# VectorE block turns and a DRAM scratch for x columns 512-1023 at three borders, with split K loops on TensorE

## The chip, the cores and the metric

One core of one Trainium2 chip runs the whole program. The metric is the device time of one execution in microseconds (us), median of several runs; lower is better. TensorE (PE) multiplies matrices into PSUM banks of 128 x 512 float32, VectorE (DVE) and ScalarE (ACT) do everything elementwise, GpSimd (POOL) does a few small powers, and SyncE (SP) issues nearly all DMAs, in the order of its queue.

## The reference, cut to what matters

A trunk of two layers on x of 256 tokens and 1024 columns, float32. `@` is a matrix product.

```python
x = x + moba_mixer(rms_norm(x, g), w_qkv, ..., w_o)        # layer 0
x = x + sqrelu_mlp(rms_norm(x, g), w1, w2)
x = x + retention_mixer(rms_norm(x, g), w_in, w_out)       # layer 1
x = x + sqrelu_mlp(rms_norm(x, g), w1, w2)

def sqrelu_mlp(h, w1, w2):        # w1: 1024 x 4096, w2: 4096 x 1024
    return square(relu(h @ w1)) @ w2
```

`w_in` is 1024 x 6144 (q, k, v and a gate), `w_out` is 2048 x 1024.

## The kernel before

**Number form.** Every float32 operand is split into a rounded part `hi` and the rest `lo`; a product is hi*hi + hi*lo + lo*hi. A weight chunk is 1 MB. It goes through a ring of four slots (`raw`, `hi`, `lo`): SP loads it to `raw` (`load`), ScalarE makes `hi`, VectorE makes `lo` (both in functions called `split`), TensorE multiplies and counts `used`. `split_ahead(g, s)` splits the chunk three places ahead of chunk (g, s). `load` waits until VectorE has made `lo` of the chunk that sat in the slot before.

**Two forms of product.** The token form (`token_chunk`, L539 to L541) has tokens on the PSUM partitions and adds into x. The feature form (`wide_feature_form`, L635 and L638) has features on the partitions: a chunk gives 256 features, as two PSUM banks, each over eight K tiles of 128 x columns. For one K tile and one bank it issues a matmul of 512 columns (weight hi by both halves of h) and one of 256 (weight lo by h hi); this text calls the two a pair. A chunk is 16 pairs. Chunks take banks `acc[0:2]` and `acc[2:4]` in turn, and TensorE waits on `acc_free` until VectorE has read the banks that the chunk two before left.

**The three borders.** Where a token form ends and a feature form begins, x has to be turned from tokens-on-partitions to columns-on-partitions and scaled by a gain to give `hT_hi` and `hT_lo` (together `h_both`). The row scale 1/rms is applied later. There are three such places: w_o of layer 0 to w1 of layer 0 (border 1, norm 1), w2 of layer 0 to the q and k columns of w_in (border 2, norm 2), and w_out to w1 of layer 1 (border 3, norm 3). x is updated in four pieces (`update_x`, L1243 or L1245): columns 0-511 of token tiles 0 and 1, and columns 512-1023 of token tiles 0 and 1. The last of the four can start only when the token form has ended.

**How x is turned before the change.** (a) TensorE: `transpose_x` (L649) transposes 128 x 128 pieces into `scr`; ScalarE (`norm_hi`, L815) and VectorE (`norm_lo`, L1055) make hT from it. So it is for all columns at border 1, and for columns 512-1023 (K tiles 4 to 7) at borders 2 and 3. (b) VectorE and a DRAM scratch, for columns 0-511 at borders 2 and 3: `turn_blocks` (L1062) transposes 32 x 32 blocks into `stage_b`, SP writes them with eight DMAs of 64 KB (L369) to `x_rows`, and reads them back with two DMAs of 256 KB, one for each token tile (L373), into `stage_a`; the read of a tile waits for that tile's four writes. `half_hi` (L822) and `half_lo` (L1070) make hT from that.

**Behind a border.** In w1, VectorE and ScalarE go through a body for every chunk: ScalarE copies a part of the banks to `stage_a` (L945) and makes hi of the next chunk, VectorE adds (L1270), frees the banks, squares (L1273), makes lo of a chunk (L1046) and the rest of the activation (L1278). For q and k the same place has the copy L968, the add L1317, three more passes for rope (L1321 to L1325), and lo of a chunk (L1046). Each engine runs its queue strictly in the order written, and semaphores tie them together.

## Time and profile before

| | us |
|---|---|
| median of 3 runs | 663.09 |
| lowest and highest | 661.23 and 663.13 |
| the profiled execution, device time | 662.9 |
| its span, first to last instruction | 661.1 |
| PE busy | 655.7 (99%) |
| DVE busy | 430.3 (65%) |
| ACT busy | 332.4 (50%) |

The profile is one execution. Its page gives for each engine the busy time, and for groups of instructions what ended the idle time ahead of them. The chain of work that ended last runs through TensorE for 99% of the span, so what counts is what TensorE issues and where it stands still. Device time is 1.8 us more than the span.

### The profile page before, as it was taken

Reading aid. Unit: us, or ns where it says so; the run is one execution under the profiler, and the core shown is the slowest. Engines: PE = TensorE matmul, PEld = TensorE weight load, DVE = VectorE, ACT = ScalarE, POOL = GpSimd, SP = SyncE. Lnnn points to the kernel's source line nnn. Section 1 sums busy time; section 2 is a strip of 40 time slices with the busy share of each in tenths; the row PEclk is TensorE's granted clock in tenths of the full one; section 3 lists DMA queues with packets and bytes.
Section 4 is the critical chain, followed back from the end, with each engine's and each line's share of the span. In section 5 each row is a group of like instructions: output and inputs, shape, how many; then the busy total and the mean of one; then the engine's idle time right before and its main releaser. Section 6 shows DMA issues by size and latency. Waiting matters only on the chain.

```text
span 661.1 us, 8673 instructions
## 1 busy us (share of the span) xinstructions
PE 655.7 (99%) x3248; PEld 553.4 (84%) x3248; DVE 430.3 (65%) x481; ACT 332.4 (50%) x435; POOL 26.8 (4%) x29
## 2 busy tenths in 40 slices
PE   8999999999999999999999999999999999999998
PEld 7888888888888888888888888888888888888887
DVE  6798656877776445549984765765588777744531
ACT  7777664655554333454445555554465555533320
POOL 0163000000000000000000000000000000000000
PEclk9999999999999999999999999999999999999999
DMA  9965457766555657554655657649847655565500
GB/s 325 389 220 190 128 152 246 202 188 188 187 189 192 192 192 257 194 183 154 225 192 193 191 161 276 197 149 288 234 148 216 193 193 183 191 208 195 187 1 32
DMA packets 90766, 129.30 MB, mean 196 GB/s; under 512 B 3312, under 2 KB 50928, under 8 KB 90736
## 3 DMA queue, kind: packets, MB, share of 16 engines
q1 hardware_dynamic: 90448, 127.58, 59.6%
q0 software_dynamic: 288, 1.31, 0.5%
q8 instruction: 20, 0.33, 0.2%
q14 instruction: 10, 0.08, 0.0%
HBM read 124.68 MB, written 4.19 MB: 195 GB/s over the span
## 4 chain that ended last, share of the span: by engine, by line
PE 99%; DVE 0%; issue 0%; DVEq 0%
PE acc L635 23%; PE acc L539 19%; PE acc L541 19%; PE acc L540 19%; PE acc L638 11%; PE acc L586 1%; PE acc L583 1%; PE acc L592 1%; PE acc L658 1%; PE scr L541 1%; PE scr L540 1%; PE scr L539 1%; PE scr L671 1%; PE scr L682 1%; PE scr L703 1%; PE scr L766 1%
## 5 line engine op out<-in xcount | busy, mean ns | idle before, releaser
L1046 DVE TENSOR_TENSOR lo<-raw,hi 128x2048 fp32r<-128x2048 f32 x108 | 247.1, 2288 | 109.6 <-ACT hi L806 109.5
L806 ACT ACTIVATE hi<-raw 128x2048 fp32r<-128x2048 f32 x108 | 207.0, 1918 | 139.4 <-PE acc L541 137.4
L635 PE MATMUL acc<-h_both,hi 128*128 128x512 f32 x640 | 224.0, 396 | 0.0
L638 PE MATMUL acc<-h_both,lo 128*128 128x256 f32 x640 | 178.3, 279 | 0.0
L635 PEld LDWEIGHTS acc<-h_both,hi 128*128 128x128 f32 x640 | 120.1, 188 | 28.5
L638 PEld LDWEIGHTS acc<-h_both,lo 128*128 128x128 f32 x640 | 120.5, 188 | 0.0
L539 PE MATMUL acc<-hi,aT_hi 128*128 128x512 f32 x252 | 98.1, 389 | 0.0
L541 PE MATMUL acc<-hi,aT_lo 128*128 128x512 f32 x252 | 98.0, 389 | 0.0
L540 PE MATMUL acc<-lo,aT_hi 128*128 128x512 f32 x252 | 98.0, 389 | 0.0
L539 PE MATMUL acc<-hi,h_both 128*128 128x512 f32 x208 | 83.4, 401 | 0.0
L541 PE MATMUL acc<-hi,h_both 128*128 128x512 f32 x208 | 81.2, 390 | 0.0
L540 PE MATMUL acc<-lo,h_both 128*128 128x512 f32 x208 | 81.0, 389 | 0.0
L945 ACT COPY stage_a<-acc 128x512 f32<-128x512 f32 x32 | 18.7, 585 | 75.2 <-PE acc L638 75.2
L541 PEld LDWEIGHTS acc<-hi,aT_lo 128*128 128x128 f32 x252 | 47.3, 188 | 9.9
L540 PEld LDWEIGHTS acc<-lo,aT_hi 128*128 128x128 f32 x252 | 47.3, 188 | 9.8
L539 PEld LDWEIGHTS acc<-hi,aT_hi 128*128 128x128 f32 x252 | 47.3, 188 | 9.7
L541 PEld LDWEIGHTS acc<-hi,h_both 128*128 128x128 f32 x208 | 39.0, 188 | 8.5
L540 PEld LDWEIGHTS acc<-lo,h_both 128*128 128x128 f32 x208 | 39.1, 188 | 7.7
L539 PEld LDWEIGHTS acc<-hi,h_both 128*128 128x128 f32 x208 | 39.1, 188 | 7.7
L1270 DVE TENSOR_TENSOR stage_a<-acc,stage_a 128x512 f32<-128x512 f32 x32 | 22.1, 691 | 24.4 <-ACT stage_a L945 24.4
L1273 DVE SCALAR_TENSOR_TENSOR stage_a<-stage_a 128x512 f32<-128x512 f32 x32 | 22.2, 693 | 4.7 <-DVE stage_a L1270 0.6
L541 PE MATMUL acc<-hi,zT_lo 128*128 128x512 f32 x64 | 24.9, 389 | 0.0
(132 smaller groups left out, 582.5 us busy)
## 6 DMA issues: line engine op xcount, KB each, us to landing
raw<-in_mlp_w SPq DMA_DIRECT2D x64, 1024.0 KB, 5.4
raw<-in_r_w_in SPq DMA_DIRECT2D x24, 1024.0 KB, 5.1
raw<-in_a_w_qkv SPq DMA_DIRECT2D x8, 1024.0 KB, 9.8
raw<-in_r_w_out SPq DMA_DIRECT2D x8, 1024.0 KB, 5.2
raw<-in_a_w_qkv SPq DMA_DIRECT2D x16, 256.0 KB, 6.1
raw<-in_a_w_o SPq DMA_DIRECT2D x4, 1024.0 KB, 5.0
z_rows<-stage_a SPq DMA_DIRECT2D x32, 64.0 KB, 1.8
stage_b<-z_rows SPq DMA_DIRECT2D x8, 256.0 KB, 2.8
```

The costliest lines, as they stand in the source:

```text
L539: nc.tensor.matmul(dst, a_hi, b_hi, start=first, stop=False)
L540: nc.tensor.matmul(dst, a_hi, b_lo, start=False, stop=False)
L541: return nc.tensor.matmul(dst, a_lo, b_hi, start=False, stop=last)
L583: nc.tensor.matmul(acc[:, t, :], hT_hi[:, k, tokens[t]], w_hi, start=k == 0, stop=False)
L586: nc.tensor.matmul(acc[:, t, :], hT_lo[:, k, tokens[t]], w_hi, start=False, stop=False)
L635: nc.tensor.matmul(bank, feat_view(hi, s)[:, kt, o * P:(o + 1) * P], h_both[:, kt, :, :].rearrange("p b t -> p (b t)"), start=kt == 0, sto ...
L638: m = nc.tensor.matmul(bank[:, 0:SEQ], feat_view(lo, s)[:, kt, o * P:(o + 1) * P], hT_hi[:, kt, :], start=False, stop=kt == KD - 1)
L806: nc.scalar.activation(hi[:, s, :], raw[:, s, :], ACT.Copy).then_inc(hi_ready, 1)
L945: nc.scalar.copy(sq, pair).then_inc(cross_ready, 1)
L1046: nc.vector.tensor_tensor(lo[:, s, :], raw[:, s, :], hi[:, s, :].bitcast(F32), ALU.subtract).then_inc(lo_ready, 1)
L1270: nc.vector.tensor_tensor(sq, pair, sq, ALU.add).then_inc(dv.sem, 1)
L1273: nc.vector.scalar_tensor_tensor(sq, sq, 0.0, sq, ALU.max, ALU.mult).then_inc(sq_ready, 1)
```

## The change

Columns 512-1023 of x are now turned at all three borders by way (b); way (a) is left for columns 0-511 at border 1 alone. There are five turns by way (b) in place of two, and `x_rows` has five parts. 24 of the 32 TensorE transposes go.

TensorE starts the first three feature chunks of a border with K tiles 0 to 3 alone (`first_features`), in six banks: `acc[0:4]` and `scr[0:2]`. Then it goes through the same three chunks with K tiles 4 to 7. The fourth chunk is a normal `wide_feature_form`; it takes `acc[2:4]`, the banks of the second chunk.

```diff
-            def wide_feature_form(g, s, bank0, hT_need=None):
+            def feature_products(bank, s, o, kt):
+                nc.tensor.matmul(bank, feat_view(hi, s)[:, kt, o * P:(o + 1) * P],
+                                 h_both[:, kt, :, :].rearrange("p b t -> p (b t)"),
+                                 start=kt == 0, stop=False)
+                return nc.tensor.matmul(bank[:, 0:SEQ], feat_view(lo, s)[:, kt, o * P:(o + 1) * P],
+                                        hT_hi[:, kt, :], start=False, stop=kt == KD - 1)
+            def wide_feature_form(g, s, bank0):
                 chunk_in(g, s)
                 pe.wait_ge(acc_free, bank0 + 2)
...
+            def first_features(g, bank0, norm):
+                for part in range(2):
+                    for s in range(3):
+                        if part == 0:
+                            chunk_in(g, s)
+                            if s < 2:
+                                pe.wait_ge(acc_free, bank0 + 2 * s + 2)
+                        for o in range(2):
+                            bank = acc[:, 2 * s + o, :] if s < 2 else scr[:, o, :]
+                            for kt in range(4 * part, 4 * part + 4):
+                                if s == 0 and o == 0:
+                                    pe.wait_ge(hT_ready, 4 + 8 * norm + kt + 1)
+                                m = feature_products(bank, s, o, kt)
+                        if part == 1:
+                            m.then_inc(used, 1)
...
-            transpose_x(1, range(4, KD))
             def mlp(layer, norm):
-                wide_feature_form(C_W1[layer] // 4, 0, B_W1[layer], hT_need=4 + 8 * norm)
-                for s in range(1, 4):
-                    wide_feature_form(C_W1[layer] // 4, s, B_W1[layer] + 2 * s)
+                first_features(C_W1[layer] // 4, B_W1[layer], norm)
+                wide_feature_form(C_W1[layer] // 4, 3, B_W1[layer] + 2 * 3)
...
             mlp(0, 1)
-            transpose_x(2, range(4, KD))
-            wide_feature_form(C_QK // 4, 0, B_QK, hT_need=4 + 8 * 2)
-            for c in range(1, 8):
+            first_features(C_QK // 4, B_QK, 2)
+            for c in range(3, 8):
                 wide_feature_form(C_QK // 4 + c // 4, c % 4, B_QK + 2 * c)
```

On VectorE, a block turn follows each update of columns 512-1023, and `half_lo` comes ahead of the split of the fourth chunk (on ScalarE `half_hi` comes behind the squares and behind the same split):

```diff
             update_x(0, 1, C_WO + 3, 2, TOK_WO + 1, tiles=[0])
+            turn_blocks(TURN_WO, [0])
             norm_lo(1, range(4))
             update_x(0, 1, C_WO + 3, 2, TOK_WO + 1, tiles=[1])
-            norm_lo(1, range(4, KD))
+            turn_blocks(TURN_WO, [1])
             split_ahead(C_WO // 4, 3)
             def mlp(layer, norm):
                 norm_factors(norm)
+                half_lo(TURN_WO if layer == 0 else TURN_WOUT_1)
                 split_ahead(C_W1[layer] // 4, 0)
...
-            half_lo(1)
-            update_x(2, 1, C_WOUT + 7, 2, TOK_WOUT + 1)
-            norm_lo(3, range(4, KD))
+            half_lo(TURN_WOUT_0)
+            for t in range(TT):
+                update_x(2, 1, C_WOUT + 7, 2, TOK_WOUT + 1, tiles=[t])
+                turn_blocks(TURN_WOUT_1, [t])
```

On SP, the new turns are put behind loads that wait for VectorE's earlier splits:

```diff
-                with sp.Fori(1, 4) as i:
+                for s in range(2):
+                    load(1 + C_W1[layer] // 4, s, feat_view, w1_w[layer][4 + s])
+                turn_x(TURN_WOUT_1 if layer == 1 else TURN_WO)
+                for s in range(2, RING):
+                    load(1 + C_W1[layer] // 4, s, feat_view, w1_w[layer][4 + s])
+                with sp.Fori(2, 4) as i:
...
+            for c in range(8):
+                if c == 7:
+                    turn_x(TURN_W2_1)
+                load(C_QK // 4 + c // 4, c % 4, feat_view, qk_w[c])
```

The bodies behind the border read `scr[0:2]` instead of `acc[0:2]` for the third chunk; for that the first group of four is written out ahead of the loop. The block turns after columns 0-511 of w2 in layer 0 are also put between the two updates.

The places in the order. VectorE at border 2 before, from the last lo of the token form on (`x` is the residual, `nrm` and `ssq` belong to 1/rms):

```order
L1046 TENSOR_TENSOR lo<-raw,hi 128x2048 [waits hi_ready] x4
L1245 SCALAR_TENSOR_TENSOR x<-acc,nrm,x 128x512 [waits tok0_ready]
L1245 SCALAR_TENSOR_TENSOR x<-acc,nrm,x 128x512 [waits x_ready,used]
L1055 SCALAR_TENSOR_TENSOR h_both<-scr,gcol,h_both 128x256 [waits x_ready,hT_hi_ready]
L1055 SCALAR_TENSOR_TENSOR h_both<-scr,gcol,h_both 128x256 [waits hT_hi_ready] x3
L1085 TENSOR_TENSOR nrm<-ssq 128x2 [waits ssq_ready]
L1086 TENSOR_SCALAR nrm<-nrm 128x2 [waits dve_step]
L1089 TENSOR_TENSOR nrm<-nrm 128x2 [waits pow_ready]
L1090 TENSOR_SCALAR nrm<-nrm 128x2 [waits dve_step]
L1046 TENSOR_TENSOR lo<-raw,hi 128x2048 [waits hi_ready,tables_r_in,r_ready]
```

and the same place after:

```order
L1078 TENSOR_TENSOR lo<-raw,hi 128x2048 [waits hi_ready] x4
L1281 SCALAR_TENSOR_TENSOR x<-acc,nrm,x 128x512 [waits tok0_ready]
L1097 STREAM_TRANSPOSE stage_b<-x 128x4x4x32 [waits x_ready,x_out0]
L1281 SCALAR_TENSOR_TENSOR x<-acc,nrm,x 128x512 [waits used]
L1097 STREAM_TRANSPOSE stage_b<-x 128x4x4x32 [waits x_ready,x_out1]
L1121 TENSOR_TENSOR nrm<-ssq 128x2 [waits ssq_ready]
L1122 TENSOR_SCALAR nrm<-nrm 128x2 [waits dve_step]
L1125 TENSOR_TENSOR nrm<-nrm 128x2 [waits pow_ready]
L1126 TENSOR_SCALAR nrm<-nrm 128x2 [waits dve_step]
L1106 SCALAR_TENSOR_TENSOR h_both<-stage_a,gcol,h_both 128x256 [waits hT_hi_ready,r_ready]
L1106 SCALAR_TENSOR_TENSOR h_both<-stage_a,gcol,h_both 128x256 [waits hT_hi_ready] x3
L1078 TENSOR_TENSOR lo<-raw,hi 128x2048 [waits hi_ready,tables_r_in]
```

Two block turns came in, the second update has one of them ahead of it, and the four `h_both` passes moved behind the small work on 1/rms.

TensorE at border 2 before, from the last product of w2 on:

```order
L541 MATMUL acc<-hi,aT_lo_51 128x512
L649 MATMUL scr<-ident,x 128x128 [waits x_ready,hT_ready] x4
L649 MATMUL scr<-ident,x 128x128 [waits x_ready] x4
L635 MATMUL acc<-h_both,hi 128x512 [waits hT_ready,acc_free,lo_ready]
L638 MATMUL acc<-h_both,lo 128x256
L635 MATMUL acc<-h_both,hi 128x512 [waits hT_ready]
```

and after, the same place, then the first product of the second part, which waits for K tile 4, and the first of the fourth chunk:

```order
L556 MATMUL acc<-hi,aT_lo_51 128x512
L642 MATMUL acc<-h_both,hi 128x512 [waits hT_ready,acc_free,lo_ready]
L645 MATMUL acc<-h_both,lo 128x256
L642 MATMUL acc<-h_both,hi 128x512 [waits hT_ready]
...
L645 MATMUL scr<-h_both,lo 128x256
L642 MATMUL acc<-h_both,hi 128x512 [waits hT_ready]
L645 MATMUL acc<-h_both,lo 128x256
...
L645 MATMUL scr<-h_both,lo 128x256
L642 MATMUL acc<-h_both,hi 128x512 [waits acc_free,lo_ready]
L645 MATMUL acc<-h_both,lo 128x256
```

The transposes are gone, and the first product of K tile 4 stands 24 pairs behind the border.

## Rows read from the trace of the kernel before

**Rows 1.** The page: chain that ended last by engine, and the costliest VectorE group.

```profile
PE 99%; DVE 0%; issue 0%; DVEq 0%
...
L1046 DVE TENSOR_TENSOR lo<-raw,hi 128x2048 fp32r<-128x2048 f32 x108 | 247.1, 2288 | 109.6 <-ACT hi L806 109.5
```

**Rows 2.** The timeline of PE at border 1: start us, us, operation, [idle before].

```profile
111.66 0.39 PE L541 MATMUL acc<-hi,oT_lo 128*128 128x512 f32 x1
...
112.84 0.66 PE L649 MATMUL scr<-ident,x 128*128 128x128 f32 x4 [0.35 <-DVE x L1243]
113.25 0.48 PE L635 MATMUL acc<-h_both,hi 128*128 128x512 f32 x1
```

**Rows 3.** The timeline of PE at border 2.

```profile
290.62 0.39 PE L541 MATMUL acc<-hi,aT_lo 128*128 128x512 f32 x1
...
292.27 0.47 PE L635 MATMUL acc<-h_both,hi 128*128 128x512 f32 x1
```

**Rows 4.** The timeline of PE at border 3.

```profile
480.69 0.39 PE L541 MATMUL acc<-hi,zT_lo 128*128 128x512 f32 x1
...
482.28 0.47 PE L635 MATMUL acc<-h_both,hi 128*128 128x512 f32 x1
```

**Rows 5.** A stretch over border 2: us, PE busy, its granted clock, DMA share, GB/s.

```profile
288.00:292.30 4.30, 3.89 (x23) 1.00 0.48 146
```

**Rows 6.** The timeline of DVE: updates at border 1 and 2.

```profile
112.09 0.69 DVE L1243 TENSOR_TENSOR x<-acc,x 128x512 f32<-128x512 f32 x1 [0.83 <-PE acc L541]
...
289.83 0.75 DVE L1245 SCALAR_TENSOR_TENSOR x<-acc,nrm,x 128x512 f32<-128x512 f32 x1
```

**Rows 7.** The timeline of DVE: update and `half_lo` at border 3.

```profile
478.08 1.69 DVE L1070 SCALAR_TENSOR_TENSOR h_both<-stage_a,gcol,h_both 128x256 fp32r<-128x256 f32 x4 [3.54 <-ACT h_both L822]
479.68 0.68 DVE L1243 TENSOR_TENSOR x<-acc,x 128x512 f32<-128x512 f32 x1
```

**Rows 8.** The timeline of DVE: the two block turns in w2, layer 0.

```profile
248.44 1.30 DVE L1062 STREAM_TRANSPOSE stage_b<-x 128x512 f32<-128x512 f32 x2 [0.15 <-DVE x L1245]
```

**Rows 9.** The timeline of SP's queue: the eight writes of that turn.

```profile
249.18 3.96 SPq L369 DMA_DIRECT2D x_rows<-stage_b  x8
```

**Rows 10.** All 16 writes L369: us from issue to landing.

```profile
DMA to landing us min/median/max: 1.7/1.8/2.9
```

**Rows 11.** All 4 reads L373: us from issue to landing.

```profile
DMA to landing us min/median/max: 2.7/2.9/4.5
```

**Rows 12.** The second read of the turn in w2, alone.

```profile
DMA to landing us min/median/max: 3.1/3.1/3.1
```

**Rows 13.** The timeline of ACT: split behind border 2; `half_hi` at border 3.

```profile
296.58 1.90 ACT L806 ACTIVATE hi<-raw 128x2048 fp32r<-128x2048 f32 x1
...
477.56 1.69 ACT L822 ACTIVATE h_both<-stage_a,gcol 128x256 fp32r<-128x256 f32 x4
```

**Rows 14.** The timeline of ACT in w1, layer 0: copies, third and fourth chunk.

```profile
130.57 0.59 ACT L945 COPY stage_a<-acc 128x512 f32<-128x512 f32 x1 [2.23 <-PE acc L638]
...
136.22 0.59 ACT L945 COPY stage_a<-acc 128x512 f32<-128x512 f32 x1 [2.73 <-PE acc L638]
```

**Rows 15.** The timeline of DVE in w1, layer 0: body of the third chunk.

```profile
131.19 0.69 DVE L1270 TENSOR_TENSOR stage_a<-acc,stage_a 128x512 f32<-128x512 f32 x1 [0.82 <-ACT stage_a L945]
...
135.21 0.68 DVE L1278 TENSOR_TENSOR aT_lo<-stage_a,aT_hi 128x512 f32 x1
```

**Rows 16.** The timeline of ACT in q and k: copies, second and third chunk.

```profile
303.65 0.59 ACT L968 COPY stage_a<-acc 128x512 f32<-128x512 f32 x1 [2.89 <-PE acc L638]
...
309.20 0.59 ACT L968 COPY stage_a<-acc 128x512 f32<-128x512 f32 x1 [3.14 <-PE acc L638]
```

**Rows 17.** The timeline of DVE in q and k: adds, first and second chunk.

```profile
300.82 0.68 DVE L1317 TENSOR_TENSOR stage_a<-acc,stage_a 128x512 f32<-128x512 f32 x1
...
305.92 0.68 DVE L1317 TENSOR_TENSOR stage_a<-acc,stage_a 128x512 f32<-128x512 f32 x1
```

**Rows 18.** All TensorE transposes of x: duration ns min/median/max.

```profile
L649 PE MATMUL scr<-ident,x x32: 270/272/329, 108.3 to 482.3; 128*128 128x128 f32 x32
```

More of the change, by code:

```diff
@@ L92 @@
 QKV_ORDER = [0, 2, 1, 3, 4, 5]
+TURN_WO, TURN_W2_0, TURN_W2_1, TURN_WOUT_0, TURN_WOUT_1 = range(5)
+TURNS = 5
+TURN_NORM = [1, 2, 2, 3, 3]
+TURN_HALF = [1, 0, 1, 0, 1]
 SLOTS = 4 * 6 + 4
@@ L428, in _ @@
             load_w2(0)
-            with sp.Fori(0, 2) as i:
-                for s in range(RING):
-                    load(i + C_QK // 4, s, feat_view, qk_w[i * 4 + s])
+            for c in range(8):
+                if c == 7:
+                    turn_x(TURN_W2_1)
+                load(C_QK // 4 + c // 4, c % 4, feat_view, qk_w[c])
             def turn_z(h):
@@ L930, in _ @@
             act.wait_ge(gcol_in, 16)
-            norm_hi(1, range(KD))
+            norm_hi(1, range(4))
             def mlp(layer, norm):
@@ L936, in mlp, with hidden @@
                 split_ahead(C_W1[layer] // 4, 0)
-                with act.Fori(0, 4) as i:
-                    for s in range(4):
-                        g = i + C_W1[layer] // 4
-                        act.wait_ge(used, g * 4 + (s + 1 + RING))
-                        act.wait_ge(aT_ready, i * 4 + (16 * layer + s + 1))
-                        sq = stage_a[:, s % 2, :].rearrange("p (o t) -> p o t", o=2)
-                        pair = acc[:, 2 * (s % 2):2 * (s % 2) + 2, SEQ:2 * SEQ]
-                        nc.scalar.copy(sq, pair).then_inc(cross_ready, 1)
-                        split(g + 1, s)
-                        act.wait_ge(sq_ready, i * 4 + (16 * layer + s + 1))
-                        nc.scalar.activation(aT_hi[:, bass.ds(i * 8 + 2 * s, 2), :], sq,
-                                             ACT.Copy).then_inc(aT_hi_ready, 1)
+                half_hi(TURN_WO if layer == 0 else TURN_WOUT_1)
+                def hidden(i, s, banks):
+                    g = i + C_W1[layer] // 4
+                    act.wait_ge(used, g * 4 + (s + 1 + RING))
+                    act.wait_ge(aT_ready, i * 4 + (16 * layer + s + 1))
+                    sq = stage_a[:, s % 2, :].rearrange("p (o t) -> p o t", o=2)
+                    nc.scalar.copy(sq, banks[:, :, SEQ:2 * SEQ]).then_inc(cross_ready, 1)
+                    split(g + 1, s)
+                    act.wait_ge(sq_ready, i * 4 + (16 * layer + s + 1))
+                    nc.scalar.activation(aT_hi[:, bass.ds(i * 8 + 2 * s, 2), :], sq,
+                                         ACT.Copy).then_inc(aT_hi_ready, 1)
+                for s in range(4):
+                    hidden(0, s, feature_banks(s))
+                with act.Fori(1, 4) as i:
+                    for s in range(4):
+                        hidden(i, s, acc[:, 2 * (s % 2):2 * (s % 2) + 2, :])
                 for n in range(2):
@@ L1030, in _ @@
                         store_zT(HR - 1, t)
-            half_hi(1)
-            norm_hi(3, range(4, KD))
+            half_hi(TURN_WOUT_0)
             mlp(1, 3)
@@ new lines, in hidden @@
+                def hidden(i, s, banks):
+                    c = i * 4 + (16 * layer + s)
+                    cross = i * 4 + (CROSS_W1[layer] + s + 1)
+                    sq = stage_a[:, s % 2, :].rearrange("p (o t) -> p o t", o=2)
+                    dve.wait_ge(cross_ready, cross)
+                    nc.vector.tensor_tensor(sq, banks[:, :, 0:SEQ], sq, ALU.add).then_inc(dv.sem, 1)
+                    dve.wait_ge(dv.sem, i * 4 + (dv.n + s + 1))
+                    dve.sem_inc(acc_free, 2)
+                    nc.vector.scalar_tensor_tensor(sq, sq, 0.0, sq, ALU.max,
+                                                   ALU.mult).then_inc(sq_ready, 1)
+                    split(i + (C_W1[layer] // 4 + 1), s)
+                    k = bass.ds(i * 8 + 2 * s, 2)
+                    dve.wait_ge(aT_hi_ready, c + 1)
+                    nc.vector.tensor_tensor(aT_lo[:, k, :], sq, aT_hi[:, k, :].bitcast(F32),
+                                            ALU.subtract).then_inc(aT_ready, 1)
@@ L1280, in mlp @@
+                for s in range(4):
+                    hidden(0, s, feature_banks(s))
+                with dve.Fori(1, 4) as i:
+                    for s in range(4):
+                        hidden(i, s, acc[:, 2 * (s % 2):2 * (s % 2) + 2, :])
                 dv.n += 16
@@ L1287, in mlp @@
                         if layer == 0 and n == 1 and kg == 3:
-                            half_lo(0)
+                            half_lo(TURN_W2_0)
                     if layer == 0 or n == 0:
-                        update_x(1 + 2 * layer, n, C_W2[layer] + 8 * n + 7, 2 * n, TOK_W2[layer] + n,
-                                 scale=2)
-                        if layer == 0 and n == 0:
-                            turn_blocks(0)
+                        for t in range(TT):
+                            update_x(1 + 2 * layer, n, C_W2[layer] + 8 * n + 7, 2 * n, TOK_W2[layer] + n,
+                                     scale=2, tiles=[t])
+                            if layer == 0:
+                                turn_blocks(TURN_W2_0 + n, [t])
             def last_update():
@@ L1307, in _ @@
             mlp(0, 1)
-            norm_lo(2, range(4, KD))
             norm_factors(2)
+            half_lo(TURN_W2_1)
             dve.wait_ge(tables_r_in, 32)
```

86 lines of the change are left out of this document (34 added, 52 removed).

## The prediction

> **What bounds the kernel now.** I read the chain of work that ended last first: TensorE holds 99% of it [rows 1], so a change is worth only what it takes from, or adds to, TensorE's own queue. So I next read TensorE's timeline at the three borders that the change touches, from the last product of the token form to the first of the feature form. At border 1 these start at 111.66 and 113.25 [rows 2], at border 2 at 290.62 and 292.27 [rows 3], at border 3 at 480.69 and 482.28 [rows 4]. Then I read VectorE's timeline and SP's queue for the parts out of which the new way to K tiles 4 to 7 is made.
>
> Two paces are needed. A feature chunk of 16 pairs takes 5.65 us in w1 of layer 0: the copies of two chunks in a row start at 130.57 and 136.22 [rows 14]. It takes 5.55 for q and k: 303.65 and 309.20 [rows 16]; I use 5.55 for border 3 too, an estimate. So a pair takes 0.353 or 0.347. A pair streams 768 columns, so a product of 512 takes 0.23. With that, TensorE would be free for the next product at 111.89, 290.85 and 480.92. I call these B1, B2 and B3.
>
> **What goes.** The gaps from B to the first feature product are 1.36, 1.42 and 1.36 us. They hold eight transposes each and a wait for the last update of x (0.35 at border 1 [rows 2]). All eight go at every border, and the first product now needs K tiles 0 to 3 only, which are ready at B or within the first pairs. Sum: 4.14 us gone.
>
> The duration of a transpose is no measure of that: its row says 272 ns [rows 18], and 24 of them would be 6.5 us, more than the whole gaps. They overlap in the array. The Trainium skill, TensorE: Matmul & The Clock Gate, Part 4: PE-mode transpose, gives about 275 ns for one in a kernel's context. Taken as the cost of each, it would make 6.6 us out of the 24, and the sum below would come out 2.5 us lower; the trace has the same duration, but not the same cost.
>
> **What comes in (1): the wait for K tile 4.** TensorE now does 24 pairs on K tiles 0 to 3 and then needs K tile 4: 24 x 0.353 = 8.48 us behind B1, 24 x 0.347 = 8.33 behind B2 and B3. That is at 120.37, 299.18 and 489.25. K tile 4 is at the end of a chain whose parts are all in the trace:
>
> - The last update of x. At border 1 it starts at 112.09 and takes 0.69 [rows 6]. At borders 2 and 3 it now has the other tile's block turn ahead of it. A block turn takes 0.65 (1.30 for two) and starts 0.15 after the update that it waits for [rows 8]. So at border 2: 289.83 + 0.75 [rows 6] + 0.15 + 0.65 = 291.38, and at border 3: 479.68 + 0.68 [rows 7] + 0.15 + 0.65 = 481.16; the last update starts then.
> - The last block turn. It ends at 112.09 + 0.69 + 0.15 + 0.65 = 113.58, at 291.38 + 0.75 + 0.15 + 0.65 = 292.93, and at 481.16 + 0.68 + 0.15 + 0.65 = 482.64.
> - The writes. The first starts about 0.1 behind its block turn, and eight take 3.96 to issue [rows 8, 9], so 0.495 each. At borders 1 and 3 the first tile's four are out by then; three more issues follow the first: + 0.1 + 1.49. At border 2 the two updates stand close together, SP is still at the first tile's four, and the eight run on from 291.38: 291.48 + 7 x 0.495 = 294.95.
> - The last write lands 1.8 after its start [rows 10], and only then the read of tile 1 is issued. It lands 2.7 to 4.5 later [rows 11]; I take 3.1, that of the second read in w2 [rows 12], since a load of 1 MB is issued right behind it there as here.
> - Landed: 113.68 + 1.49 + 1.8 + 3.1 = 120.07, 294.95 + 1.8 + 3.1 = 299.85, and 482.74 + 1.49 + 1.8 + 3.1 = 489.13.
> - ScalarE's hi, and 0.52 later VectorE's lo, which takes 1.69 / 4 = 0.42 [rows 7, 13], and some 0.1 for two semaphores: + 1.05. K tile 4 is ready at 121.12, 300.9 and 490.18.
>
> The waits are 0.75, 1.7 and 0.95. Then K tiles 5 to 7 come every 0.42, and TensorE could take them every 0.35: another 0.2 each. Sum: 0.95 + 1.9 + 1.15 = 4.0 us. The rows' ends give from 0.5 less (write 1.7, read 2.7) to 2.5 more (write 2.9, read 4.5) at each border.
>
> What stands ahead of this on the engines is covered. ScalarE's squares and split end at 298.48 at border 2 in their present place [rows 13], ahead of the landing, and they start earlier now, since the four passes on `scr` are gone. VectorE's factors for 1/rms only need these squares. SP: the two loads ahead of the turn in w1 wait for lo of chunks that were split before the border. The third chunk's lo at border 1 stands behind the second block turn: 113.58 + 2.29 [rows 1] = 115.9, needed 16 pairs behind B1, at 117.5. Lo of the fourth chunk now waits behind `half_lo`, but it is needed only 48 pairs behind the border. Without that cover the latter would cost all of `half_lo` and 2.29 more.
>
> **What comes in (2): the wait for banks.** Before, a chunk's banks have a whole chunk's time (5.55 or 5.65) more to be read. After, the second chunk ends only 8 pairs behind the first, the third 8 pairs behind the second, and the fourth wants the second's banks at once: 16 pairs, 5.65 or 5.55, behind the end of the first. VectorE can free them only after the whole body of the first chunk. From the rows: the copy starts 0.37 after a chunk's last pair (113.25 + 3 x 5.65 = 130.20 against 130.57 [rows 2, 14]), the add 0.62 after the copy, the last piece of the body 4.64 after the copy (135.21) and lasts some 0.6 [rows 14, 15]. Then the second chunk's add, 0.69, and 0.15 until the banks are given free [rows 8, 15]: 0.37 + 4.64 + 0.6 + 0.84 = 6.45. Waits: 0.80 at border 1, 0.90 at border 3. For q and k the copy starts 0.28 behind (292.27 + 2 x 5.55 = 303.37 against 303.65 [rows 3, 16]), the add again 0.62 later, and two adds in a row stand 5.10 apart where VectorE has no idle time (300.82 and 305.92 [rows 17]): 0.28 + 0.62 + 5.10 + 0.84 = 6.84, a wait of 1.29. Sum: 3.0 us. This wait does not shrink when K tile 4 comes early, since both its ends move with it. Later chunks catch up: VectorE's body takes less than a chunk, and the third chunk's banks in `scr` stand in nobody's way.
>
> **The sum.** - 4.14 + 4.0 + 3.0 = + 2.9 us on the profiled execution's 662.9, so 665.8. That execution lies 0.2 below the median of the runs shown, which I leave out.
>
> **Rivals.**
> 1. The turn is covered: the writes and the read overlap better than in the rows, and K tile 4 is there when the 24 pairs are done. That leaves - 4.14 + 3.0: 661.8, not slower. It needs the 9.2 us from B1 to K tile 4 to shrink below 8.48, and the 10.05 at border 2 below 8.33. The lowest landings give 8.7 and 9.55, so it speaks against it; for it, that the queue of DMAs is emptier here than at the turns in the trace.
> 2. Slow reads: one of the four reads took 4.5 [rows 11]. Each one that does so here adds 1.4 us: 667.2 with one, 670.0 with three.
> 3. The clock. Over border 2, TensorE stood still for 0.41 of 4.30 us and was granted 1.00 all the while [rows 5], its level of 2.4 GHz. A wait of 1.9 us is longer than any that the trace shows at a border. If the clock fell to 1.2 GHz for the 8 pairs behind it, these would take 2.8 us more: 668.6 with one border, 674.2 with all. The Trainium skill, TensorE: Matmul & The Clock Gate, Part 1: The HAM clock gate, has TensorE fall to the lower level after standing idle; the trace shows no fall at a border, and nothing between 0.41 and 1.9.
> 4. Faster: VectorE's queue is ahead of my count and neither wait shows. Then only the gaps' 4.14 remain: 658.8. Against it stands that the body of rows 14 and 15 would have to be 0.8 shorter.
> 5. The transposes cost their duration after all (by rows 18, 2.4 us more is saved): 663.4.
>
> **Chances.** The forecast 0.55 (its own range 664.4 to 667.2, from 0.5 less at each border to half of what the longest landing of one would add); rival 1 0.13; rival 2 0.18; rival 3 0.04; rival 4 0.07; rival 5 0.03. A measurement of this kernel can tell some 0.3% from no change, which is 2.0 us: 661.1 to 665.1. Of the forecast's 0.55 I put 0.20 below 665.1. So the same: 0.20 + 0.13 + 0.03 = 0.36; slower: 0.35 + 0.18 + 0.04 = 0.57; faster: 0.07. The range runs from rival 1's 661.8 to 668.6, two slow reads or one border at the lower clock.
>
> **What would show it.** In the waits of the changed kernel: TensorE waiting for VectorE's `h_both` (lo of `half_lo`) in three places, about 0.9, 1.9 and 1.1 us with the four K tiles together, and for VectorE's add in front of the fourth chunk, 0.8, 1.3 and 0.9. The first feature product should start 0.23 behind the last token product. No idle time elsewhere; granted clock 1.00. I am wrong if the read lands within 2 us, or if the fourth chunk starts without a wait; and if TensorE waits for lo of weights, a split that I called covered was not.

## The result, and the profile after

The changed kernel takes 667.73 us (median of 7 runs, 665.88 to 669.08) against 663.09 for the kernel before (7 runs, 660.5 to 664.42). The ratio is 1.0067, 95% interval 1.0048 to 1.0085: slower, as forecast, by 4.6 us where 2.9 were forecast on 662.9. The profiled execution is one of 667.73 with a span of 666.0, against 661.1 before. The median lies inside the range on record, 661.8 to 668.6, but 0.5 above the forecast's own, 664.4 to 667.2.

TensorE's waits in the changed kernel, in total, times and longest:

```profile
PE acc L642 <- DVE h_both L1106: 4.1, 3, 1.7
PE acc L688 <- DVE sT L1160: 1.7, 1, 1.7
PE acc L642 <- DVEq L1364: 1.0, 1, 1.0
PE acc L642 <- DVEq L1309: 0.9, 2, 0.6
```

The three waits for `h_both` are K tile 4 at the three borders; L688 is the start of the program, as before. DVEq is VectorE's sequencer, which counts the banks free. The two rows with it are the fourth chunk's wait for its banks, at L1364 for q and k and at L1309 in w1. Both waits that the prediction named are there, at their places, three times each, and there is no other at a border.

The timeline of PE after: the last token product and the first feature product at border 3, then K tile 4 and the fourth chunk at borders 1, 2 and 3 ([rows 2 to 4] show the borders before):

```profile
481.17 0.39 PE L556 MATMUL acc<-hi,zT_lo 128*128 128x512 f32 x1
481.39 0.39 PE L642 MATMUL acc<-h_both,hi 128*128 128x512 f32 x1
...
120.49 0.51 PE L642 MATMUL acc<-h_both,hi 128*128 128x512 f32 x1 [1.09 <-DVE h_both L1106]
129.86 0.47 PE L642 MATMUL acc<-h_both,hi 128*128 128x512 f32 x1 [0.63 <-DVEq L1309]
...
299.02 0.51 PE L642 MATMUL acc<-h_both,hi 128*128 128x512 f32 x1 [1.26 <-DVE h_both L1106]
308.88 0.47 PE L642 MATMUL acc<-h_both,hi 128*128 128x512 f32 x1 [1.00 <-DVEq L1364]
...
491.74 0.50 PE L642 MATMUL acc<-h_both,hi 128*128 128x512 f32 x1 [1.72 <-DVE h_both L1106]
493.42 0.63 PE L642 MATMUL acc<-h_both,hi 128*128 128x512 f32 x1
...
502.36 0.47 PE L642 MATMUL acc<-h_both,hi 128*128 128x512 f32 x1 [0.31 <-DVEq L1309]
```

The first feature product starts 0.22 behind the last token product, where before it took 1.59 (480.69 to 482.28 [rows 4]): the gap is gone. At border 3 there is something new. A product of 512 columns that lasts 0.39 lasts 0.63 at 493.42. The same stretch by windows (us, PE busy and count, granted clock, DMA share, GB/s):

```profile
491.70:493.40 1.70, 1.66 (x8) 0.97 0.56 197
493.40:496.50 3.10, 3.10 (x12) 0.50 0.07 17
496.50:499.00 2.50, 2.50 (x16) 0.95 0.84 258
```

TensorE's clock fell to 0.50, its level of 1.2 GHz, 1.7 us after the wait had ended, and stayed there for some 3.1 us. That cost half of this stretch, about 1.5 us. TensorE had stood still for 1.72 before it. At borders 1 and 2, behind 1.09 and 1.26, the clock did not fall.

The time can be laid out by TensorE's own starts. First feature product to fourth chunk, three chunks with all that waits in them: 110.78 to 129.86, 289.13 to 308.88, 481.39 to 502.36 after, which is 19.08, 19.75 and 20.97 us; before 17.04, 16.73 and 16.72. That is + 9.3 us. The gaps give - 4.1. Ahead of border 1, where TensorE's work is the same, this execution was 1.1 us quicker, and from the fourth chunks on to the next border or the end it was 0.8 us slower. Sum: + 4.9, the difference of the spans.

### The profile page after: what moved, and what is told of

Its sections match the earlier page's. It is cut to its first block, busy times and chain, and to the rows that moved or that the text cites. A ratio compares the mean times of both kernels' runs of the same rounds, so it can differ in the third digit from the quotient of the medians.

```text
span 666.0 us, 8527 instructions
## 1 busy us (share of the span) xinstructions
PE 655.6 (98%) x3224; PEld 552.2 (83%) x3224; DVE 433.5 (65%) x487; ACT 333.5 (50%) x435; POOL 26.8 (4%) x29
## 4 chain that ended last, share of the span: by engine, by line
PE 90%; DVE 3%; DMA 2%; ACT 1%; SPq 1%; issue 1%; DVEq 0%; ACTq 0%
PE acc L642 19%; PE acc L556 18%; PE acc L555 18%; PE acc L554 18%; PE acc L645 9%; DMA stage_a<-x_rows 2%; DVE lo L1078 1%; SPq L378 1%; ACT hi L832 1%; DMA x_rows<-stage_b 1%; PE acc L688 1%; PE scr L556 1%; PE scr L555 1%; PE scr L554 1%; PE acc L601 1%
## 5 line engine op out<-in xcount | busy, mean ns | idle before, releaser
L642 PE MATMUL acc<-h_both,hi 128*128 128x512 f32 x592 | 210.4, 399 | 6.0 <-DVE h_both L1106 4.1
L645 PE MATMUL acc<-h_both,lo 128*128 128x256 f32 x592 | 166.8, 282 | 0.0
L642 PEld LDWEIGHTS acc<-h_both,hi 128*128 128x128 f32 x592 | 111.8, 189 | 34.7 <-DVE h_both L1106 5.0
L645 PEld LDWEIGHTS acc<-h_both,lo 128*128 128x128 f32 x592 | 112.6, 190 | 0.1
L1307 DVE TENSOR_TENSOR stage_a<-acc,stage_a 128x512 f32<-128x512 f32 x30 | 20.7, 691 | 22.3 <-ACT stage_a L972 22.2
L554 PE MATMUL acc<-hi,zT_hi 128*128 128x512 f32 x64 | 24.9, 389 | 0.0
```

Source lines behind the costliest of these rows:

```text
L554: nc.tensor.matmul(dst, a_hi, b_hi, start=first, stop=False)
L642: nc.tensor.matmul(bank, feat_view(hi, s)[:, kt, o * P:(o + 1) * P], h_both[:, kt, :, :].rearrange("p b t -> p (b t)"), start=kt == 0, sto ...
L645: return nc.tensor.matmul(bank[:, 0:SEQ], feat_view(lo, s)[:, kt, o * P:(o + 1) * P], hT_hi[:, kt, :], start=False, stop=kt == KD - 1)
L1307: nc.vector.tensor_tensor(sq, banks[:, :, 0:SEQ], sq, ALU.add).then_inc(dv.sem, 1)
```

## The experiments

What the kernels were to tell apart: whether the three terms of the sum (gaps, K tile 4, banks) are real and add up, whether the fall of the clock comes from the wait, and where the gain is when both waits are gone. Each ratio is against the kernel before, run on the same chip beside it: median 663.98 in the first group of experiments, 662.82 in the second, 663.86 in the third. The clock given for an execution is TensorE's mean granted clock over it; one fall of some 3 us made it 0.997 in the profiles.

**The gaps alone.** The kernel before without the 24 transposes:

```diff
-            transpose_x(1, range(4, KD))
...
-            transpose_x(2, range(4, KD))
...
-            transpose_x(3, range(4, KD))
```

(and `norm_hi` and `norm_lo` for K tiles 4 to 7 replaced by semaphore increments)

> The kernel before without the 24 transposes of columns 512-1023 at the borders and without the eight passes each of ScalarE and VectorE behind them (four hi and four lo per border); nothing takes their place, so K tiles 4 to 7 keep the values of an earlier norm and the output is not the reference's. It measures the first term of the sum by itself. My theory (the gaps of 1.36, 1.42 and 1.36 us go whole): 4.1 us under the kernel before. The rival that a transpose costs its 272 ns: 6.5 us under. If the matmuls behind only fill the place (nothing gained): the same as before.

Measured: 660.3, ratio 0.9949 (0.9933 to 0.9966), so 3.4 us under, interval 2.3 to 4.4. 6.5, the transposes' durations, is out, and so is nothing gained; 4.1 lies inside the interval. Its trace shows TensorE with no wait at all but the one at the start of the program, and something that I had not looked for: all 40 feature chunks take 5.65 us, where before 16 took 5.65 and 24 took 5.55. The timeline of ACT in this kernel, copies of the second to the fourth chunk of q and k; before they stood 5.55 apart [rows 16]:

```profile
300.48 0.59 ACT L968 COPY stage_a<-acc 128x512 f32<-128x512 f32 x1 [3.24 <-PE acc L638]
...
306.14 0.59 ACT L968 COPY stage_a<-acc 128x512 f32<-128x512 f32 x1 [3.25 <-PE acc L638]
...
311.79 0.59 ACT L968 COPY stage_a<-acc 128x512 f32<-128x512 f32 x1 [3.24 <-PE acc L638]
```

The six executions lie within 1.0 us (660.08 to 661.11), while the 23 of the kernel before beside them reach from 661.89 to 665.85. I come back to this below.

**The banks alone.** The changed kernel with the fourth chunk in `scr[2:4]`:

```diff
-                wide_feature_form(C_W1[layer] // 4, 3, B_W1[layer] + 2 * 3)
+                wide_feature_form(C_W1[layer] // 4, 3, B_W1[layer] + 2 * 3, in_scr=True)
...
-                wide_feature_form(C_QK // 4 + c // 4, c % 4, B_QK + 2 * c)
+                wide_feature_form(C_QK // 4 + c // 4, c % 4, B_QK + 2 * c, in_scr=c == 3)
```

> The changed kernel with the fourth chunk of each border in scr[2:4], so that it waits for no bank. My theory: the waits of 0.8, 1.3 and 0.5 to 0.9 us in front of the fourth chunk are gone and nothing is late in their place; the wait for K tile 4 stays (1.2, 1.3, 1.9 us idle in the changed kernel's trace), and with it the fall of TensorE's clock in part of the executions. 2.6 to 3.0 us under the changed kernel: about 665. Rival (VectorE's backlog is what counts, the wait only moves to the fifth chunk): no gain, 667.7.

Measured: 667.98, ratio 1.0064 (1.0047 to 1.0082). That is a miss: the changed kernel has 1.0067 and, run again below, 1.0064, both on other chips, so no gain can be seen. Its waits:

```profile
PE acc L642 <- DVE h_both L1107: 4.8, 3, 1.9
...
PE acc L642 <- DVEq L1365: 0.3, 1, 0.3
```

The waits for banks did go (0.3 of 1.9 is left, at a later chunk), so the rival that I wrote, the wait only moving on, is wrong too: it holds for 0.3. Where the gain went is not fully shown. Three things point the other way. The three waits for K tile 4 were 0.7 us longer than in the changed kernel's first profile, though its second has 5.4, more than here. The clock was below 1.000 in 5 of 6 executions. And in w1 of layer 0 the chunks behind the border took 5.65, where behind a wait for banks they had taken 5.55; the next but one experiment shows this last without the others. The clock behind border 2, where TensorE had waited 1.67 us:

```profile
303.00:306.00 3.00, 3.00 (x11) 0.54 0.16 41
```

**The DRAM trip left out.** The changed kernel, with `half_hi` and `half_lo` of the three new turns reading `stage_b`:

```diff
             def turn_x(turn):
+                if turn in SHORT:
+                    return
...
+                source = x_blocks if turn in SHORT else None
...
-                                         half_columns(kt), ACT.Copy,
+                                         half_columns(kt, source), ACT.Copy,
```

> The changed kernel with the DRAM trip of the three new turns left out: half_hi and half_lo read VectorE's blocks in stage_b directly, so the blocks are not put together across partitions and the output is not the reference's. The 24 writes and 6 reads of these turns are gone. My theory: no wait for K tile 4, so also no fall of the clock: granted 1.000 in every execution. The waits for banks stay (3.0 us), so - 4.1 + 3.0: about 662, 5 to 6 us under the changed kernel. Rival (the clock falls by itself in some executions, not from the wait): 0.997 appears here too, and the gain is 4.0 only, 663.7.

Measured: 663.0, ratio 0.9988 (0.9973 to 1.0003), 5.1 us under the changed kernel by the ratios. The clock was 0.999 or 1.000 in all twelve executions. The rival, a clock that falls by itself, does not hold. That the DMAs and not the wait make it fall stays possible here, since both are gone; the four-chunk kernels below keep the DMAs without the wait. The waits are the banks' and nothing else:

```profile
PE acc L647 <- DVEq L1318: 1.0, 2, 0.5
PE acc L647 <- DVEq L1373: 1.0, 1, 1.0
```

They also show the size of this term, free of the rest. The 16 pairs among which the wait stands took 6.33, 6.80 and 6.34 us at the three borders, where 16 pairs without a wait took 5.55, 5.65 and 5.55 in the same stages: 0.78, 1.15 and 0.79 more.

**Neither wait, three chunks.** Both edits at once:

> The changed kernel in its three-chunk form with both edits at once: the fourth chunk in scr[2:4], and the DRAM trip of the three new turns left out (output not the reference's). It tests whether the two waits add up. Theory: neither wait for K tile 4 nor one for banks at the borders; what is left is VectorE's lag, which showed as 0.26 us at one later chunk when only the banks were freed. - 4.1 us on the gaps, all chunks at 5.65 since nothing sets the pace anew: 660.3 to 660.8, in a spread of 1.0 to 1.2. Rival (one wait takes the place of the other): 662 or more, with waits for VectorE's add behind the border.

Measured: 661.33, ratio 0.9967 (0.9955 to 0.9979); twelve executions from 660.10 to 662.14, of which four fall inside the 660.3 to 660.8 that I gave and one just under, and the spread of 2.0 is wider than forecast. Against the trip left out alone it is 1.4 us less by the ratios. 2.7 us of waits are gone and one of 0.6 came in at a later chunk (16 pairs of 6.24), so 2.1 net. The pace can hold the rest. In the trace of the kernel above, the chunks of both w1 stages ran at 5.55 behind the wait for banks; here, without one, all of w1 ran at 5.65, and only q and k behind one wait of 0.43 at 5.55. 24 chunks times 0.1 us is 2.4. Between these two profiles the waits were made good whole: from first feature product to next token product, the three stages took 226.05 us with them and 226.34 without. But the profiled execution of the kernel above, 660.88, is one of its three quickest; eight of its twelve lie between 662.83 and 663.74, about 2 above the median here, as if nothing was given back. So the stretch behind a wait can give back up to its whole length, and does not do so in every execution.

**A later K tile 4.** The changed kernel with three more passes of ScalarE ahead of `half_hi`:

```diff
                     act.wait_ge(xT_half_in[t], 16 * (turn + 1))
+                if turn in LATE_TURNS:
+                    act.wait_ge(ssq_ready, 4 * TURN_NORM[turn] + 4)
+                    for k in range(3):
+                        act.wait_ge(late, LATE_TURNS.index(turn) * 3 + k)
+                        nc.scalar.activation(junk[:], x[:, 0, 0:NC], ACT.Square).then_inc(late, 1)
+                    act.wait_ge(late, LATE_TURNS.index(turn) * 3 + 3)
```

> The changed kernel with three more passes of ScalarE (0.63 us each, results unused) and one more semaphore wait between the landing of the turned columns and half_hi, in the three new turns: K tile 4 comes 2.0 us later at each border. My theory of the clock (a longer wait brings the fall to the lower level): idle waits of 3.1, 3.2 and 3.7 us, and behind each a stretch at 1.2 GHz, granted clock about 0.992 in every execution; 6.0 us of waits + up to two more falls of 1.4: 7 to 9 us over the changed kernel, 675 to 677. Rival (the fall has nothing to do with the wait's length): clock as in the changed kernel, 0.997 in most and 1.000 in some, and exactly 6 us more.

Measured: 678.85, ratio 1.0241 (1.0215 to 1.0268); four executions of 675.24, 678.21, 679.5 and 680.0 with granted clocks of 0.995, 0.990, 0.987 and 0.987. The windows behind the wait at borders 1, 2 and 3 in the fastest of them:

```profile
123.00:128.00 5.00, 4.99 (x27) 1.00 0.10 22
...
305.00:311.00 6.00, 5.94 (x25) 0.72 0.22 64
...
500.40:506.00 5.60, 5.51 (x23) 0.70 0.17 31
```

The waits ahead of them were 3.15, 3.39 and 3.45 us. The clock fell behind two of the three. So the longer wait makes the fall more frequent (0.997 in most became 0.995 to 0.987 in all four), which the rival excludes; but it is no rule for one wait: 3.15 us brought none here, and 1.67 us did in the kernel with free banks, where 1.94 us in the same execution did not. The profiled 675.24 is 7.5 above the first profile of the changed kernel: 5.9 of longer waits and one more fall of about 1.5. The other three lie 1.2 to 3.0 us above my range, at lower clocks; the step from 0.995 to 0.987 goes with up to 4.8 us, and whether these falls were more or longer is not shown, since none of the three was profiled.

**The changed kernel again.**

> The changed kernel once more, beside the variants and on their chip. Expected by the sum from the first profile: 4.6 us over the kernel before (ratio 1.007), in a spread of 665.9 to 669.1 by two causes that differ from execution to execution: whether TensorE's clock falls behind a wait for K tile 4 (0.997 against 1.000, some 1.4 us for one fall), and the pace of the feature chunks behind each wait (5.55 or 5.65 us for 16 pairs). If the clock is the main cause, the executions with 1.000 are 1.4 us or more under those with 0.997.

Measured: 667.62, ratio 1.0064 (1.0043 to 1.0085). With the first seven, that makes 15 executions. In nine the clock is 0.997: 667.27 to 669.55, mean 668.5. In five it is 1.000: 665.27 to 666.8, mean 666.0. One is 0.999, 667.19. The two groups do not overlap, and differ by 2.5 us. The 1.4 that I had expected at least held. Both profiles are of executions at 0.997, so how long the waits were without a fall is not on record.

**Four chunks, eight banks.** A kernel that leaves nothing out. K tiles 0 to 3 of four chunks come first, the feature chunks go round all eight banks, and the split of the fourth chunk moves ahead of the squares and of `half_lo`:

```diff
-                pe.wait_ge(acc_free, bank0 + 2)
+                pe.wait_ge(acc_free, bank0 - 2)
...
-                    for s in range(3):
+                    for s in range(4):
...
+                split_ahead(C_W1[layer] // 4, 0)
                 norm_factors(norm)
                 half_lo(TURN_WO if layer == 0 else TURN_WOUT_1)
-                split_ahead(C_W1[layer] // 4, 0)
```

> Complete kernel: K tiles 0 to 3 of FOUR chunks first (32 pairs, 11.1 us of cover in place of 8.3), all eight banks in turn for feature chunks (a chunk waits for the banks of four chunks before), and the split of the fourth chunk ahead of the squares on ScalarE and ahead of half_lo on VectorE. My theory: K tile 4 is ready 9.2 to 10.1 us behind a border and a slow read adds 1.4, so neither wait is left, and the clock stays at 1.000: - 4.1 us on the kernel before, about 659. Rival (VectorE cannot keep up with four chunks that end 2.8 us apart, and lo of weights comes late): TensorE waits for lo L1078 behind the border, 1 to 3 us at each, 661 to 667.

Measured: 662.51, ratio 0.9980 (0.9965 to 0.9996). Both waits are gone at every border in its profile, as I had expected, but not the time of 659; and no lo of weights was late, so the rival's mechanism is not there. One new wait stood behind q and k, in front of the first value chunk:

```profile
PE acc L554 <- DVEq L1365: 1.5, 1, 1.5
```

VectorE starts a q and k chunk every 5.1 us, TensorE one every 5.65, and VectorE had not caught up with the four that had ended close together: its last add started at 335.15, 0.6 us after TensorE was free. One of the twelve executions, 665.18, had a clock of 0.997; the others lie between 660.85 and 663.55. The value chunk takes over the banks of an earlier q and k chunk, but its wait asks for the counts of later ones, which those banks do not need. With the wait four counts earlier:

```diff
-                token_form(h + C_VG // 4, 0, 2, h * 4 + B_VG, 0, hT)
+                token_form(h + C_VG // 4, 0, 2, B_VG - 4 if first else h * 4 + B_VG, 0, hT)
```

> Complete kernel: the four-chunk form with eight banks, with one wait mended: the first value chunk of the retention stage waits for the banks of the fifth q and k chunk only, which it takes over, not for the seventh. In the four-chunk form's trace TensorE stood there for 1.46 us. Theory: it is 1.5 us faster than the four-chunk form (662.5 on the chip of the first job), if VectorE's lag behind q and k has caught up by the next need; rival: the lag of 6 us only shows at the next wait (k_cur or the gate's banks), and nothing is gained.

Measured: 660.77, ratio 0.9963 (0.9951 to 0.9975), eleven executions from 659.96 to 661.15, clock 1.000 in each. All that is left of TensorE's waits in its profile:

```profile
PE acc L688 <- DVE sT L1161: 1.7, 1, 1.7
```

The wait was worth 1.1 us by the ratios, of its 1.46, and VectorE's lag did not come up again. Run once more on the third chip, it gave the same ratio:

> The four-chunk form with the mended wait once more, as the measure for the two kernels beside it. Expected: 660.8, within 1.2 us of each other, 0.3 to 0.4% under the kernel before (ratio 0.996); all feature chunks behind the borders at 5.65 us in the profile, as the first time.

Measured: 660.86, ratio 0.9963 (0.9950 to 0.9977), nine executions from 659.07 to 661.29. It beats both kernels: 0.37% under the one before, by the ratios 1.0% under the changed one. Not as forecast, the spread was 2.2, and this trace, of the quickest execution, had 13 chunks in w1 of layer 1 at 5.55, behind two chunks that took 5.70 and 5.81, with no wait shown there. VectorE's four passes of lo, and TensorE's first product of K tile 4, at that border:

```profile
488.80 1.67 DVE L1107 SCALAR_TENSOR_TENSOR h_both<-stage_a,gcol,h_both 128x256 fp32r<-128x256 f32 x4 [3.22 <-ACT h_both L850]
...
489.34 0.50 PE L642 MATMUL acc<-h_both,hi 128*128 128x512 f32 x1
```

Each pass takes 0.42, so K tile 4 was ready just as TensorE came to it, and the pairs there took 0.39 to 0.46 in place of 0.35: a wait too short for the profile to mark it. In the first profile of this kernel the passes start 2.2 us ahead of that product, and the pace stayed at 5.65.

These kernels also part the wait from the DMAs. They make all the writes and reads of the changed kernel, behind the same borders, and have no wait at one, beyond these hundredths. In the 20 executions of this last kernel and the 20 of the two kernels below with one more matmul, the clock was 0.999 or 1.000 in each. So the DMAs without the wait brought no fall.

**The pace.** Two ideas. A wait sets it anew (the twelve executions that the expectation gives to the kernel without the waits were six):

> The kernel before without its 24 border transposes and their eight passes (output not the reference's, K tiles 4 to 7 are stale), but with TensorE waiting at each border for the last update of x, as the transposes did. It tests the pace: without any wait (the same kernel without this one) every feature chunk took 5.65 us and twelve times in a row fell within 1.0 us of each other. Theory (a wait sets the pace of the chunks behind it anew, to 5.55 or 5.65, by where in TensorE's rhythm it ends): idle of about 0.9 us at each border, 2.7 us in all, given back by up to 0.1 for each of 40 chunks; times spread over 2 us or more, median 661 to 663. Rival (the pace has nothing to do with waits): all chunks 5.65, spread 1 us as without the wait, and 2.7 us more, 663.0.

```diff
             def mlp(layer, norm):
 
+                pe.wait_ge(x_ready, 4 * norm)
                 wide_feature_form(C_W1[layer] // 4, 0, B_W1[layer], hT_need=4 + 8 * norm)
...
+            pe.wait_ge(x_ready, 8)
             wide_feature_form(C_QK // 4, 0, B_QK, hT_need=4 + 8 * 2)
```

Measured: 663.69, ratio 1.0000 (0.9987 to 1.0014), twelve executions from 661.62 to 664.13: four between 661.6 and 662.5, eight between 663.4 and 664.2. The waits were 0.79, 0.84 and 0.78. The spread of 2.5 against 1.0 without them, in two groups, is what the theory asks for, but the one profiled execution is of the upper group and has all chunks at 5.65, so a chunk of 5.55 behind these waits was not seen. The median is 0.7 above both the top of the theory's 661 to 663 and the rival's 663.0.

Or a shift of TensorE's rhythm without a wait does, by one more matmul ahead of the first feature product in the kernel above:

```diff
+                                if s == 0 and o == 0 and kt == 0:
+                                    nc.tensor.matmul(bank[:, 0:64], feat_view(hi, s)[:, kt, 0:P],
+                                                     hT_hi[:, kt, 0:64], start=True, stop=True)
```

> The same with one more matmul of 64 columns ahead of the first feature product of each border (its result is overwritten): no wait, only a shift in TensorE's rhythm. Theory (the pace of the chunks behind is a matter of where the rhythm of 512- and 256-column matmuls starts): the pace of the 8 to 16 chunks behind each border changes to 5.55 at one border or more, and stays so for the whole stretch; up to 4.0 us under the kernel beside it if it does at all three. Rival (only a wait sets the pace anew): all 40 chunks stay at 5.65 and the time is 0.2 us more.

> The same with 192 columns in place of 64, so another shift. Theory: as for 64 columns, and at other borders than there, if the length of the shift decides. Rival: all 40 chunks stay at 5.65 and the time is 0.3 us more.

Measured: 660.91, ratio 0.9969 (0.9957 to 0.9980), and 661.19, ratio 0.9966 (0.9956 to 0.9977). In both profiles the chunks stayed at 5.65, but for the first of each stretch, which holds the added matmul (5.73 and 5.67). This theory fell for both lengths: such a shift alone does nothing.

## Why the prediction was right, point by point

**Direction and size.** The sum gave 665.8. The five executions with the clock at 1.000 have a mean of 666.0, 0.2 above it. The median is 1.9 above it, and beyond the forecast's own range, and in nine of 15 executions the clock falls. So the direction and the three terms came as forecast, but 667.73 is the sum together with the third rival, to which I had given 0.04. In the profile the terms are - 4.1 for the gaps, + 5.3 for K tile 4, + 2.4 for the banks and + 1.5 for the clock, so + 5.1 where the sum had + 2.9. That the mean at 1.000 meets the sum so closely is in part luck, since the term for K tile 4 was too small and no such execution was profiled.

**The gaps, 4.14 us.** The first feature product follows the last token product at 0.22 us, and nothing else is late. Taken alone they are worth 3.4 us (interval 2.3 to 4.4). If that is truly less than 4.1, the pace is a likely reason, since 24 of 40 chunks had the faster one before and none has it without the gaps; the interval does not show it. The warning that the 272 ns of a transpose [rows 18] are not its cost held, and the rival of 663.4 is out. The Trainium skill's figure of about 275 ns for one (TensorE: Matmul & The Clock Gate, Part 4: PE-mode transpose) agrees with the duration in the trace, and as a cost for each it is out by the same run.

**The wait for K tile 4, forecast 0.95, 1.9 and 1.15.** The first two from the trace: the 16 pairs that hold the wait took 7.11 and 7.30 us in place of 5.65, so 1.46 and 1.65. At border 3 they took 8.96; four of the five slow pairs lie among them and cost 1.2, so the wait is 2.1. Sum 5.3 against 4.0. Two steps were mis-sized. The first is the read of tile 1, for which I took 3.1 from one row [rows 12]. The three reads of tile 1 at borders 1, 2 and 3 after, us from issue to landing:

```profile
DMA to landing us min/median/max: 3.6/3.6/3.6
...
DMA to landing us min/median/max: 2.9/2.9/2.9
...
DMA to landing us min/median/max: 3.7/3.7/3.7
```

They come 0.5 later, 0.2 earlier and 0.6 later than I had them. That is the whole difference at borders 1 and 2, and 0.6 of 1.0 at border 3. The rest there is an error of the prediction's working, that at borders 1 and 3 the first tile's four writes are out when the second tile's begin. By its own figures the first tile's writes start at 481.26 and take 4 x 0.495, to 483.24, and the second tile's were to start at 482.74. The eight writes of borders 1 and 3 after, in SP's queue:

```profile
108.95 5.36 SPq L378 DMA_DIRECT2D x_rows<-stage_b  x8
...
481.73 3.78 SPq L378 DMA_DIRECT2D x_rows<-stage_b  x8
```

At border 1 there is a pause among them; at border 3 they run on without one, as the prediction had it for border 2 only, and the last one starts 3.7 behind the first feature product, where the sum had 3.3 behind B3. Rival 2 gave 1.4 for one slow read; what came were two that were less than half as slow. The chain ahead of the writes held: at border 1 the last block turn

```profile
111.81 0.71 DVE L1097 STREAM_TRANSPOSE stage_b<-x 128x512 f32<-128x512 f32 x1
```

starts 1.03 us behind the first feature product; the sum put it 1.04 behind.

**The wait for banks, forecast 0.80, 1.29 and 0.90.** Measured 0.78, 1.15 and 0.79 where the trip was left out, and 0.79 and 1.16 at borders 1 and 2 of the changed kernel. At border 3 it was 0.47, since the slow stretch lay just ahead of it and gave VectorE time. This is the part of the prediction that rests on no DMA, and it came out to 0.15. What is left is a reading: I had the chunks' ends from 5.65 and 5.55 each, but the first 16 pairs of a stretch took 5.73 and 5.63 in the trace of the kernel before, so the copies start 0.28 and 0.20 behind, not 0.37 and 0.28, and the sum is 2.7, which is what was measured. What I had not seen is that the wait can be worth less than its length when taken away.

**What I called covered** was covered: no wait for lo of weights behind a border in any of these kernels.

**The rivals.** The clock had 0.04, and its text said that the trace shows nothing between 0.41 and 1.9 us of standing still. It happened in nine of 15 executions. What was wrong is the chance, and in part the price: 8 pairs at half pace, 2.8 us, were 5 pairs and about 1.5 us in the profile. The nine executions lie 2.5 above the five on the mean; the 1.0 that one fall does not explain stays open, and longer waits in the same executions would be one reason. The Trainium skill, TensorE: Matmul & The Clock Gate, Part 1: The HAM clock gate, says that an idle TensorE is put back to the lower level; by that, the traces agree in part (0.54, 0.50 and 0.51 granted over some 3 us behind waits of 1.67, 1.72 and 2.15 us, no fall behind 1.09 to 1.56, nor behind 1.73 and 1.94). I should have given it more, since the forecast itself put a wait of 1.9 us into the program. "Faster" and "covered" are out, since both waits are there at every border. The pace of the chunks I had read as two constants, 5.65 for w1 of layer 0 and 5.55 for the rest. That was wrong: it belongs to the stretch and the execution. In the changed kernel's first profile it was 5.55 in w1 of layer 0 and 5.65 in the other two stages, the opposite of before. The 24 pairs on K tiles 0 to 3 went at 5.65 at all three borders, so their cover was 8.47 and not 8.33 at borders 2 and 3.

## What to carry to other kernels

Work put in front of a wait covers only what its own duration covers: add up the chain behind the last input (here 9.7 to 10.4 us from the first feature product to K tile 4, of which a write and a read through DRAM are about half) and take enough work for it, with room for the slowest landing. Splitting K over several banks also draws their ends together, so count when the consumer can have read each bank, and use what banks are spare: with all eight in turn neither wait was left here. On a kernel that TensorE fills, look at the granted clock behind every long wait (here the shortest with a fall was 1.67 us), in more than one execution.

## What the runs showed of the hardware that was not expected

- **A fall of the clock behind waits of some 2 us, not every time.** The same kernel had it in nine of 15 executions. In the profiles, falls stood behind waits of 1.67, 1.72, 2.15, 3.39 and 3.45 us, and none behind 1.09, 1.18, 1.26, 1.56, 1.73, 1.94 and 3.15. The five falls cost 1.4 to 1.6 us each. What decides between 1.73 without and 1.67 with a fall stays open. The windows behind the fall in the second profile of the changed kernel, wait of 2.15 us:

```profile
493.90:499.00 5.10, 5.05 (x19) 0.67 0.25 73
```

- **Two paces of the same matmuls.** 16 pairs of a 512- and a 256-column matmul take 5.65 or 5.55 us, the same for a whole stretch. Token chunks of 24 products of 512 columns took 5.44 in every trace looked at. Where a feature stretch followed a token form without a wait, its first 16 pairs took 5.63 to 5.65 at all 30 such borders of ten traces, also where the stretch before had ended at 5.55. Every stretch at 5.55 stood behind a wait or, in two traces of the four-chunk kernels, behind pairs of 0.39 to 0.46 where TensorE met K tiles 4 to 7 as they came; other waits, and other such pairs, left 5.65. The kernel before has it both ways, and 40 chunks times 0.1 us, 4.0 us, is about as wide as its spread on one chip (661.89 to 665.85 in the first group of experiments). What in TensorE the pace depends on stays open; one more matmul of 64 or 192 columns ahead of the stretch did not change it.
